# A two-model layer stack on one core: the first block worked tile by tile across its stage borders, weights first, and expert dots that read their tokens in PSUM

## The diff under test

It has two parts that don't touch each other.

**First block.** Stages are cut elsewhere. `opening_stage` loads the first tile of `x`, the identity, the second tile, then the first four weight slots, and only then the other constants, and goes on to the first up products. The other stages begin with the down products of one FFN and end with the up products of the next (`between_stage`; `mixer_stage` holds down products, norm, mixer, group norm, out product, norm and up products; `conformer_first` begins with the last down products). In `down_products` the last 10 hidden columns are done for tile 0 first and for tile 1 after, and the transposes of tile 0 stand before the last 3 columns of tile 1. `up_products` does its first 3 hidden columns for tile 0 and then for tile 1. Norms are done by tile (`tile_norm`, two scalar_tensor_tensor instead of three passes); group norm of tile 0 stands inside the attention. The conformer's small loads, vector transposes and meta tile lie beside the down products, and the norm of tile 1 beside the next stage's products. Four borders are new ones, between up and down products.

**Expert stream.** At the start of each job ACT copies the job's tokens into the PSUM banks 6 and 7 (which hold the experts' sum in the other half of a job), and the dots read them there. ACT waits for `added` and the routing, DVE's first dot waits for ACT (`tokens_laid`).

```diff
+def up_products(core, pe, ps, xT, first, up_done, gated, tile_ready=None):
+    ahead = 3 if tile_ready else 0
+    steps = [(f, (t,)) for t in range(QT) for f in range(ahead)]
+    steps += [(f, tuple(range(QT))) for f in range(ahead, FC)]
+    left = first - 1 if first else first
+    for i, (f, tiles) in enumerate(steps):
+        if ahead and f == 0:
+            tile_ready(tiles[0])
+        if f >= 4:
+            pe.wait_ge(gated, f - 3)
+        slot = core.arrived(pe, first + f // 2)
+        c0, n = tiles[0] * P, len(tiles) * P
+        free = first + min(g for g, _ in steps[i:]) // 2
+        for j in range(2):
+            w = slot[:, j * 2048:(j + 1) * 2048].rearrange("p (c n) -> p c n", c=DC)
+            for c in range(DC):
+                mm = pe.matmul(ps[:, 4 + f % 4, j * S + c0:j * S + c0 + n], w[:, c, f % 2 * P:f % 2 * P + P],
+                               xT[:, c, c0:c0 + n], start=(c == 0), stop=(c == DC - 1))
+                if j == 0 and c == 0 and free > left:
+                    mm.then_inc(core.used, free - left)
+        left = free
+        if tiles[-1] == QT - 1:
+            mm.then_inc(up_done, 1)
...
+def down_products(core, pe, ps, G, down_done, at):
+    joint = 12
+    steps = [(f, tuple(range(QT))) for f in range(joint)] + [(f, (t,)) for t in range(QT) for f in range(joint, FC)]
+    left = -1
+    for i, (f, tiles) in enumerate(steps):
+        if (f, tiles) in at:
+            at[f, tiles]()
+        slot = core.arrived(pe, f // 4)
+        free = min(g for g, _ in steps[i:]) // 4
+        for t in tiles:
+            for n in range(2):
+                mm = pe.matmul(ps[:, t * 2 + n, :], G[:, f, t * P:(t + 1) * P],
+                               slot[:, f % 4 * D + n * 512:f % 4 * D + n * 512 + 512], start=(f == 0), stop=(f == FC - 1))
+                if t == tiles[0] and n == 0 and free > left:
+                    mm.then_inc(core.used, free - left)
+            if f == FC - 1:
+                mm.then_inc(down_done, 1)
+        left = free
+N_DOWN = -(-FC // 4)
+TURN_FIRST = (FC - 3, (1,))
...
+def tile_norm(dve, link, x, t, gain, bias, small, spread_ready, rooted, normed, nth):
+    stat, rows = small[:, t, :], x[:, t, :]
+    for j in range(2):
+        link(dve.bn_stats(stat[:, 6 * j:6 * j + 6], x[:, t, j * 512:(j + 1) * 512]))
+    link(dve.bn_aggr(stat[:, 12:14], stat[:, 0:12]))
+    dve.tensor_scalar(stat[:, 14:15], stat[:, 13:14], LN_EPS, None, ALU.add).then_inc(spread_ready, 1)
+    dve.wait_ge(rooted, nth)
+    link(dve.reciprocal(stat[:, 15:16], stat[:, 14:15]))
+    link(dve.scalar_tensor_tensor(rows, rows, stat[:, 12:13], gain, ALU.subtract, ALU.mult))
+    dve.scalar_tensor_tensor(rows, rows, stat[:, 15:16], bias, ALU.mult, ALU.add).then_inc(normed, 1)
+    dve.wait_ge(normed, nth)
...
+            sp.dma_start(x[:, 0, :], ins["x"][0, 0:P, :]).then_inc(x0_loaded, 16)
+            sp.dma_start(C["ident"], consts["ident"]).then_inc(ident_loaded, 16)
+            sp.dma_start(x[:, 1, :], ins["x"][0, P:2 * P, :]).then_inc(x1_loaded, 16)
+            core.loads(sp, 0)
+            for name in CONST:
+                if name != "ident":
+                    sp.dma_start(C[name], consts[name]).then_inc(c_loaded, 16)
+            sp.dma_start(x[0:N_META, META, :], ins["meta_tokens"]).then_inc(c_loaded, 16)
+            core.loads(sp, FC // 2)
+            sp.wait_ge(c_loaded, 16 * len(CONST))
...
+            def turn_first():
+                pe.wait_ge(normed, 1)
+                turn_tile(pe, C, ps, x, 0, 0, turned)
+            def tile_ready(t):
+                if t:
+                    pe.wait_ge(normed, 2)
+                    turn_tile(pe, C, ps, x, 1, 2, turned)
+                pe.wait_ge(laid, 2 * (t + 1))
+            down_products(core, pe, ps, G, down_done, {TURN_FIRST: turn_first})
+            up_products(core, pe, ps, xT, N_DOWN, up_done, gated, tile_ready)
+        @block.scalar
+        def _(act):
+            for t in range(QT):
+                root_spread(act, small, t, spread_ready, rooted, t + 1)
+                lay_tile(act, ps, xT, t * P, 2 * t, turned, laid, t + 1)
+            silu_columns(act, ps, G, up_done, silu_done)
...
+            link = chain(dve, step)
+            dve.tensor_scalar(x[:, 0:QT, :], x[:, 0:QT, :], ALPHA, None, ALU.mult).then_inc(scaled, 1)
             dve.wait_ge(scaled, 1)
-            dve.wait_ge(down_done, 1)
+            dve.wait_ge(params, 32)
             for t in range(QT):
-                for n in range(2):
-                    half = x[:, t, n * 512:(n + 1) * 512]
-                    nc.vector.scalar_tensor_tensor(half, ps[:, t * 2 + n, :], 0.5, half, ALU.mult, ALU.add).then_inc(added, 1)
-            dve.wait_ge(added, 2 * QT)
-    core.taken += FC // 2 + n_down
+                add_down(dve, ps, x, t, down_done, added)
+                tile_norm(dve, link, x, t, gv[:, 0, :], gv[:, 1, :], small, spread_ready, rooted, normed, t + 1)
+            gate_columns(dve, ps, G, silu_done, gated)
...
+                down_products(core, pe, ps, G, down_done, {TURN_FIRST: turn_first})
+                pe.wait_ge(norm_laid, 2)
+                project_tile(IN_DSA_V, 0)
+                project_tile(IN_SB_QK, 0)
+                pe.wait_ge(normed, 2)
+                turn_tile(pe, C, ps, x, 1, 2, norm_turned)
+                pe.wait_ge(norm_laid, 4)
+                project_tile(IN_DSA_V, 1)
+                project_tile(IN_SB_QK, 1)
...
+                pe.wait_ge(g_normed, n_groups)
+                turn_tile(pe, C, ps, y, 0, 0, g_turned)
                 products(len(units) - 1)
+                out_product(0)
+                pe.wait_ge(g_normed, 2 * n_groups)
+                turn_tile(pe, C, ps, y, 1, 2, g_turned)
+                out_product(1)
+                up_products(core, pe, ps, xT, W_UP, up_done, up_gated, tile_ready)
...
+                    else:
+                        mean_groups(0)
                     invert(u)
                     if u >= 2:
                         finish(u - 2)
+                scale_groups(0)
                 finish(len(units) - 2)
                 finish(len(units) - 1)
...
+                mean_groups(1)
+                scale_groups(1)
...
-def group_norm_stage(core, C, ps, y, yT, gv, small, load_g):
...
+            def turn_first():
+                pe.wait_ge(a_normed, 2)
+                turn_tile(pe, C, ps, m.xn, 0, 0, a_turned)
+            down_products(core, pe, ps, G, down_done, {(12, (0,)): turn_vectors, TURN_FIRST: turn_first})
+            pe.wait_ge(a_laid, 3)
+            pe.wait_ge(added, 2 * QT)
...
+                if k == 0:
+                    dve.wait_ge(tokens_laid, j + 1)
                 dve.wait_ge(rows_full[slot], count)
-                dve.tensor_tensor_reduce(m.rows[:, slot, :], m.rows[:, slot, :], m.xn[:, job.tile, :],
+                dve.tensor_tensor_reduce(m.rows[:, slot, :], m.rows[:, slot, :],
+                                         ps[:, 6:8, :].rearrange("p b n -> p (b n)"),
                                          1.0, 0.0, ALU.mult, ALU.add, m.acts[:, k:k + 1]).then_inc(u_used, 1)
...
+            if j:
+                act.wait_ge(added, j)
+                act.wait_ge(routed, all_routed[j])
+            act.activation(ps[:, 6, :], m.xn[:, job.tile, 0:512], ACT.Copy)
+            act.activation(ps[:, 7, :], m.xn[:, job.tile, 512:D], ACT.Copy).then_inc(tokens_laid, 1)
```

More of the change, by code:

```diff
@@ new lines, in silu_columns, with gate_columns @@
+def silu_columns(act, ps, G, up_done, silu_done):
+    for f in range(FC):
+        act.wait_ge(up_done, f + 1)
+        act.activation(G[:, f, :], ps[:, 4 + f % 4, 0:S], ACT.Silu).then_inc(silu_done, 1)
+def gate_columns(dve, ps, G, silu_done, gated):
+    for f in range(FC):
+        dve.wait_ge(silu_done, f + 1)
+        dve.tensor_tensor(G[:, f, :], G[:, f, :], ps[:, 4 + f % 4, S:2 * S], ALU.mult).then_inc(gated, 1)
+    dve.wait_ge(gated, FC)
+def down_products(core, pe, ps, G, down_done, at):
[16 more added lines that the diff above has]
+        left = free
@@ new lines, in root_spread, with turn_tile, lay_tile @@
+def root_spread(act, small, t, spread_ready, rooted, nth):
+    act.wait_ge(spread_ready, nth)
+    act.activation(small[:, t, 14:15], small[:, t, 14:15], ACT.Sqrt).then_inc(rooted, 1)
+def turn_tile(pe, C, ps, src, t, bank, turned):
+    for half in range(2):
+        for c in range(4):
+            k = half * 4 + c
+            mm = pe.transpose(ps[:, bank + half, c * P:(c + 1) * P], src[:, t, k * P:(k + 1) * P], C["ident"])
+        mm.then_inc(turned, 1)
+def lay_tile(act, ps, xT, at, bank, turned, laid, nth):
+    for half in range(2):
+        act.wait_ge(turned, 2 * nth - 1 + half)
+        act.activation(xT[:, half * 4:half * 4 + 4, at:at + P], ps[:, bank + half, :].rearrange("p (c n) -> p c n", c=4),
+                       ACT.Copy).then_inc(laid, 1)
@@ L272, in _, with between_stage @@
+def between_stage(core, C, ps, x, xT, G, gv, small, load_rows):
```

(9 more changed lines are left out.)

513 lines of the change are left out of this document (288 added, 225 removed).

## The program it belongs to

```
for l in range(2):                                  # first block
    x = layer_norm(alpha*x + 0.5*swiglu(x, ffn1), ln1)
    y = hybrid_mixer(x, w_in, ...)                  # 4 attention kinds, group norm, then y @ w_out
    x = layer_norm(alpha*x + y, ln2)
    x = layer_norm(alpha*x + 0.5*swiglu(x, ffn2), ln3)
# second model, for two layers: x += conformer_conv(rmsnorm(x)) or diff_attention(...), then x += peer(rmsnorm(x))
def chunk(xc):                                      # peer: 128 tokens, 8 heads x 16 experts each
    expert, gate = top 16 of 128*128 key pairs per head
    act = gelu(einsum('cd,chkd->chk', xc, u_tab[expert]))    # one row of 1024 for each of 128 slots of a token
    return einsum('chk,chkd->cd', gate * act, v_tab[expert])
```

## Where the time went without the edit

| | |
|---|---|
| median of 3 runs | 3268.19 us (3261.99 to 3276.49) |
| the profiled execution | 3271.41 us, its span 3269.6 us |
| busy: PE, DVE, POOL, ACT | 2260.7, 1340.0, 1106.3, 474.4 us |
| first block and conformer, 0 to 1700 us | PE busy 72% to 100% of each 100 us |
| expert stream, 1700 us to the end | DMA 359 to 409 GB/s in nearly every stretch |

### Its profile

One profiled execution on the slowest core, in us unless ns is written; L12 is line 12 of the kernel. 1 busy time (PEld: TensorE's weight loads), 2 busy tenths in 40 slices (PEclk: granted clock), 3 DMA queues, 4 the chain that ended last, 5 costly groups with the idle time before them and its releaser, 6 DMA issues. The chain is left out here.

```text
span 3269.6 us, 28547 instructions
## 1 busy us (share of the span) xinstructions
PE 2260.7 (69%) x10683; PEld 1458.4 (45%) x10683; DVE 1340.0 (41%) x3211; ACT 474.4 (15%) x1273; POOL 1106.3 (34%) x1060
## 2 busy tenths in 40 slices
PE   6998989999998979977877076455476515740054
PEld 5854658848845758737567033111133202320011
DVE  0003531001005530017369916377607785098700
ACT  0001430000002420004147010010111002000000
POOL 0000000000000000000017775677765767668775
PEclk8998889998998789988889588667688767975588
DMA  7434224444434134442339999999999999999998
GB/s 220 151 129 116 78 85 128 154 149 134 155 124 117 52 110 149 148 141 91 129 135 407 409 408 409 379 355 409 409 409 409 382 410 409 409 409 327 399 409 345
DMA packets 323992, 833.67 MB, mean 255 GB/s; under 512 B 32825, under 2 KB 137969, under 8 KB 323856
## 3 DMA queue, kind: packets, MB, share of 16 engines
q0 software_dynamic: 152064, 553.72, 43.1%
q1 hardware_dynamic: 171792, 278.13, 25.0%
HBM read 830.12 MB, written 1.05 MB: 254 GB/s over the span
## 5 line engine op out<-in xcount | busy, mean ns | idle before, releaser
L1764 POOL DMA_INDIRECT arena<-in_f_u,arena x528 | 597.5, 1132 | 1887.4 <-POOLq L175 1701.5
L1916 DVE CUSTOM_DVE_ANT_0 arena<-arena 128x1024 f32<-128x1024 f32 x528 | 637.9, 1226 | 108.0 <-DMA arena<-in_f_u,arena 95.5
L284 PE MATMUL ps<-xT,arena 128*128 128x256 f32 x2816 | 618.0, 383 | 17.3 <-DMA arena<-in_ffn_w 13.9
L1771 POOL DMA_INDIRECT arena<-in_f_v,arena x528 | 508.6, 963 | 252.2 <-issue 140.5
L284 PEld LDWEIGHTS ps<-xT,arena 128*128 128x128 f32 x2816 | 541.2, 192 | 93.9 <-DMA arena<-in_ffn_w 14.1
L2327 PE MATMUL ps<-arena 128*32 128x512 f32 x2048 | 334.8, 783 | 230.5 <-DMA arena<-in_f_v,arena 230.4
L295 PE MATMUL ps<-arena 128*128 128x512 f32 x704 | 302.8, 592 | 0.0
L314 DVE TENSOR_TENSOR arena<-arena,ps 128x256 f32<-128x256 f32 x88 | 37.1, 421 | 623.1 <-ACT arena L308 623.1
L2327 PEld LDWEIGHTS ps<-arena 128*32 128x32 f32 x2048 | 73.6, 126 | 430.9 <-issue 429.6
L2306 PE MATMUL ps<-const_ident,arena 128*128 128x128 f32 x4 | 1.8, 448 | 325.1 <-DVE arena L1926 325.1
L295 PEld LDWEIGHTS ps<-arena 128*128 128x128 f32 x704 | 133.8, 190 | 166.7 <-issue 166.5
(11 more groups left out here) (326 smaller groups left out, 2204.2 us busy)
## 6 DMA issues: line engine op xcount, KB each, us to landing
arena<-in_ffn_w SPq DMA_DIRECT2D x92, 1024.0 KB, 7.8
arena<-in_ffn_w SPq DMA_DIRECT2D x20, 2048.0 KB, 7.8
arena<-in_f_wq SPq DMA_DIRECT2D x48, 512.0 KB, 7.6
arena<-in_a_pw_w SPq DMA_DIRECT2D x10, 2048.0 KB, 8.0
arena<-in_w_kv SPq DMA_DIRECT2D x32, 512.0 KB, 8.0
arena<-in_f_u,arena POOLq DMA_INDIRECT x528, 8.0
arena<-in_f_v,arena POOLq DMA_INDIRECT x528, 17.8
arena<-in_w_out SPq DMA_DIRECT2D x4, 2048.0 KB, 7.9
```

The lines of the kernel that those rows point to most:

```text
L284: mm = nc.tensor.matmul(ps[:, 4 + f % 4, j * S:(j + 1) * S], w[:, c, f % 2 * P:f % 2 * P + P], xT[:, c, 0:S], start=(c == 0), stop=(c == D ...
L1764: pool.indirect_dma_start(m.rows[:, slot, :], None, u_table, at).then_inc(rows_full[slot], 16)
L1771: pool.indirect_dma_start(m.rows[:, slot, :], None, v_table, at).then_inc(rows_full[slot], 16)
L1916: dve.tensor_tensor_reduce(m.rows[:, slot, :], m.rows[:, slot, :], m.xn[:, job.tile, :], 1.0, 0.0, ALU.mult, ALU.add, m.acts[:, k:k + 1]). ...
```

## On the chip

Run time went down by 5.3%.

The changed kernel takes 3099.03 us (median, 3097.4 to 3104.42), the kernel before 3267.77 beside it: ratio 0.9471, 95% interval 0.9447 to 0.9496. The forecast was 3100 us. The profiled execution took 3104.42 us, with a span of 3102.6.

A forecast was written before the change was run, and what follows sets the result against it. PE's waits at first-block borders and the opening, then gathers held beside dots in the DMA-bound expert stream, were taken as bounds. First block -129.8 and stream -38 sum to -167.8 us: 3100 us, 8-in-10 range 3078 to 3150.

The forecast's parts named there:

- The main case: Whole kernel: norm chains hidden under products and gathers beside dots no longer held, -167.8 us to 3100 us; chance 0.72.
- Borders: First block, between stages: tile 0's norm chain of 6.6 us lies beside 12.0 us of products, 5 us to spare.
- A bare border: Four new borders between up and down products: 1.6 us each, half of it the stage switch; +6.4 us.
- The opening: Start of the kernel: first up product at 13.3 us instead of 29.14, with weights issued early; -15.8 us.
- Attention to out product: First block, twice: 12.06 us gap gives 9.2, less 1 us for tile 0's group norm inside attention; -16.4 us.
- Out product to up products: First block, twice: 15.21 us gap gives back 11.5, 3.7 left for transposes and copies; -23.0 us.
- The conformer: Border before the conformer: 38.74 us less 5, plus 1 for the clock, gives 34.7; +1.5 for tile 1's later transposes.
- The clock of the up products: Border between the layers: 1 us gained because the products behind it run at a higher clock.
- The stream: Expert stream: dots reading one operand from PSUM no longer hold gathers, at 0.94 us instead of 1.99; -38 us.
- POOL is held all the same: Rival, expert stream: gathers stay held and the stream gains nothing, only -129.8 us, 3138 us; chance 0.10.
- half of what the borders give is lost: Rival, first block: norm chains don't fit their cover, 65 us stay, 3165 us; chance 0.09.
- The slower rival: Rival, expert stream: dots read PSUM at half pace, 2.29 us each, and DVE paces them, 3633 us; chance 0.04.

The follow-up runs named there:

- e9: The changed kernel with no edit, timed and profiled once more: 3098.88 us, ratio 0.9493.
- e4: Changed kernel with all 22 hidden columns of the down products done for both tiles together, tile 0's transposes behind them: 3142.11 us, ratio 0.9606.
- e5: Changed kernel with the first three columns of the up products done for both tiles together, all transposes ahead of them: 3120.22 us, ratio 0.9529.
- e8: Changed kernel with one more, empty stage at each of the four new borders: 3.5 us more in all over the four gaps.
- e12: The kernel before, with no edit, profiled a second time: its stream from the first gather took 1568.2 us.
- e1: Kernel before with only the second part of the change, tokens copied to PSUM and read there by the dots: 3240.66 us, ratio 0.9899.
- e2: Changed kernel with the tokens still copied to PSUM and waited for, but dots reading them from SBUF: 3140.84 us, ratio 0.9587.
- e3: Changed kernel with both dot inputs in SBUF and the product written to PSUM, each dot waiting for the one before: 3150.2 us, one run.

## Looking back

### Why the prediction was right, and where it missed

The main case held in its mechanism and its sum, 167.0 us for 167.8, partly because misses of opposite sign met. Part of the closeness is luck: between the first profile of the kernel before and e9 the span fell by 173.6 us, since e9 lacks the slow episode of the first profile of the changed kernel. The medians fell by 168.7 us.

- **Borders.** Each border's chain went under products, and taking either cover away brought it back (e4: 44 us, e5: 19). Tile 0's chain was put at 6.6 us and took 6.24; slack was put at 5 and was 5.5.
- **A bare border** at 1.6 us was 1.46, of which 0.58 is the switch if it costs there what an empty one costs in e8; I had 0.8.
- **The opening** was oversized by 1.9 us. The step that failed: "PE begins at 12.8 plus 0.5". SP's first issue came at 1.50 us and not 0.75, in every profile of this opening. The first product came 13.7 us after it, where I had 12.0 for 3 MB and 0.5 for the identity; that part varies, 12.2 to 13.7 us in eight profiles, so of the 1.9 us the later issue is the sure part.
- **Attention to out product** is a term of the right sum by chance: 8.2 us each was forecast, 11.05 came in layer 1, and 4.5 in layer 0 of the profiled execution. In e9 layer 0 has 142.9 us there too, 11.2 less than before. So "I take 1 us each back" was wrong: of the 12.06 us only tile 0's transposes, 1.04, are left, and one episode of slow clock, 6.7 us, hid it in the first profile. What sets such an episode off is not shown.
- **Out product to up products** was put at 11.5 us each and gave 10.5. I left 3.7 us of transposes and copies there; what is left is a tile's 1.61 three times, as tile 1's of the group norm stands inside the out product now.
- **The conformer** was undersized by 4.1 us: "5 for the transposes, the copies and the squares' chain" had about the right size (34.2 for 34.7), but its end, put at +1.5, came out at -3.1: 1.5 in the convolution, whose first products now run at full clock (8.08 us for 64 records against 10.38), and 1.6 behind it.
- **The clock of the up products** was taken at 1 us between the layers and gave 1.9: the 704 records took 155.0 us behind the border and take 153.1 now, without tile 1's transposes. The 1.4 us of the first up products are no gain of the change. The same 704 records took 153.7 and 154.0 us in two other profiles with the old first block (e12, e1) and 153.7 to 155.2 in those with the new opening, so that row of the ledger is chance.
- **The stream.** Gathers beside dots are at 0.94 us, as forecast from the one row with a PSUM operand. "A gather that starts beside a dot keeps POOL for 1.99 us" was too simple: of the 458 gathers that began during a dot in the trace before, 116 lasted over 1.1 us and 56 over 1.9, as most began near the dot's end. The sum took its gain from GB/s and did not suffer. Its 38 us became 34.1, though the pace was right. The miss is at the end. From the issue of the last gather to the end of the execution it was 24.4 us and is 28.5. The last gathers, before and then after:

```profile
3245.22 0.94 POOL L1771 DMA_INDIRECT arena<-in_f_v,arena  x1 [0.30 <-issue]
```

```profile
3074.17 0.94 POOL L2033 DMA_INDIRECT arena<-in_f_v,arena  x1 [0.31 <-issue]
```

And the transfers in the 20 us around them, 40 cells of 0.5 us from 3241 (before) and from 3074 (after):

```profile
GB/s 410 401 401 401 418 401 434 401 410 410 401 401 410 401 442 401 410 410 393 410 410 410 434 401 418 401 401 369 246 123 98 16 0 0 0 0 0 0 0 0
```

```profile
GB/s 442 418 401 418 393 410 401 393 442 418 393 426 393 401 410 393 442 418 369 262 164 139 107 57 25 25 25 33 25 25 25 25 25 33 16 0 0 0 0 0
```

Before, the rate falls to nothing within 2.5 us. After, it falls to 25 GB/s, a sixteenth of 409, and stays there for over 5 us: as if one of the 16 DMA engines were behind the others: the packets of these 5 us, 4096 bytes and 0.16 us each, follow one another nearly one at a time. The last products wait for them. The other profiles with dots from PSUM show the same trickle for 5 to 6 us, those with dots from SBUF for at most 1. This tail is 28.3 to 28.5 us in all nine profiles with dots from PSUM and 22.7 to 24.4 in the five with dots from SBUF. That the pauses of the held gathers let the engine catch up would fit both, but no run tried it, and why it falls behind stays open.
- **The rivals.** That POOL is held all the same is excluded by e1, e2 and the gathers' 0.94 us, and that half of what the borders give is lost, by the ledger. The slower rival needed a dot of 1.60 us, and it is 1.220. By the estimate from the Trainium skill, "VectorE: DVE Perf Modes", section The TRN2 errata, the dot would have been 65 ns longer from PSUM; here it is 6 ns shorter.

### What to carry to other kernels

A barrier between stages cost 0.6 us here, the norm of one tile alone ten times as much (6.24 us); cut the stages where the next work is ready, and split the work ahead of and behind a chain by tile so that each tile's chain has the other's products beside it. In these runs a gap of 5 us on TensorE cost 5.5 to 12 (e5, e4), since transposes and products behind it ran at the lower clock for a while. When GpSimd issues gathers, let a VectorE instruction beside them have no more than one input in SBUF; the dot's output in SBUF held nothing here.

### What the hardware showed that I had not expected

- A held gather ends 0.80 to 0.83 us after the end of the two-input dot, so it is the longer the earlier it began in it (e3 and the earlier trace rows): 1.13 us in one phase, 1.99 in the other. In the trace before, gathers that began within the first 0.036 us of a dot were not held (12 of them, 0.94 us), and all but one that began between 0.05 and 1.08 us into it ended so.
- In all nine profiles with dots from PSUM, whose gathers are hardly ever held, the last transfers trickle for 5 to 6 us at a sixteenth of the full rate.
- The granted clock differs between executions in one place of the mixer, 0.58 against 0.73 over 128 products, in a stretch that is 6.7 us of 276 longer.
